# Two head inversions joined in one tensor, and input products cut into five pieces of 410 columns

### What does this kernel compute?

```python
outs, lses = [], []
for gi, (window, dilation) in enumerate(((128, 1), (512, 4), (2048, 16))):
    o, l = dilated_window_attention(q[:, :, gi], k[:, :, gi], v[:, :, gi], window, dilation)
    outs.append(o); lses.append(l)
mix = jax.nn.softmax(jnp.stack(lses), axis=0)
att = jnp.sum(mix[..., None] * jnp.stack(outs), axis=0)
y_att = (att * silu(g_att)) @ w_att_out
conv = causal_short_conv(c_c * h_c, conv_w)          # 3 taps
y_conv = ((b_c * conv) * silu(g_conv)) @ w_conv_out
merged = sigmoid(gate_c) * y_conv + sigmoid(gate_a) * y_att
out = layer_norm(ALPHA * x + merged @ w_o)
```

### Which lines change?

1. In the dilation-1 step, U is no longer added in place into `Uacc`. The denominators of both heads are added into the one 128-row tensor `rz` (`zadd`, directly after each head's P·V product), the sums into a 128-row `Uf` (`uadd`). In the next slice `uadd` of the first head comes ahead of the two mask products, that of the second behind them; in the last step both come at once. The logarithm and exponential then run once over 128 rows, not twice over 64, and so does the last product. The inversion comes after the first job of the next slice, the products at the slice's middle; the separate order for the fourth slice and for the first slice of a head pair is gone.
2. For the sets 2 to 7, h and c are computed in five pieces of 410 of the 2,050 columns, the two halo columns being the first; `xO` and its halo `xP` now lie in one tensor `xC`. No separate halo job is left there. The taps wait for all pieces that they read.
3. The convolution's bank order begins at bank 0, not at 4, and the two copies into banks 4 to 7 ahead of the output projection also wait for their own engine's last work on these banks.

```diff
+        xC = at("xC", o_x, [128, 8, TOK + 32], BF16)
+        xOk, xP = xC[:, :, 32:TOK + 32], xC[:, :, 30:32]
...
+            fifths = cc >= 2
+            def piece(i):
+                c0, n = 410 * i, 410
+                w = [("xO", w) for w in range(4) if c0 - 2 < 512 * w + 512 and c0 + n - 2 > 512 * w]
+                return xC[:, :, 30 + c0:30 + c0 + n], c0, n, w + ([] if i else ["xP"])
+            def h_fifth(i):
+                src, c0, n, nm = piece(i)
+                b = cmm(u, 0, src, n, nm)
+                S.add("act", lambda e: e.activation(out=hS[i % 2][:, 0:n], in_=ps[b][:, 0:n], func=AF.Copy), writes=[("hS", i % 2)], banks=[b])
+            def c_fifth(i):
+                src, c0, n, nm = piece(i)
+                b = cmm(u, 128, src, n, nm)
+                S.add("dve", lambda e: e.tensor_tensor(out=ch[:, c0:c0 + n], in0=ps[b][:, 0:n], in1=hS[i % 2][:, 0:n], op=ALU.mult),
+                      reads=[("hS", i % 2)], writes=[("chS", ci, HD[i])], banks=[b])
+            if fifths:
+                return [job(6.4, f, i) for i in range(5) for f in (h_fifth, c_fifth)]
...
-                zs = ((Uacc[64:128, 0, sl], rz[0:64, :], 0), (Uacc[0:64, 1, sl], rz[64:128, :], 1))
-                for (z, ro, h) in zs:
-                    S.add("act", lambda e, z=z: e.activation(out=z, in_=z, func=AF.Ln), ...)
-                    S.add("act", lambda e, z=z, ro=ro: e.activation(out=ro, in_=z, func=AF.Exp, scale=-1.0), ...)
+            def zadd(m, h, ub):
+                us, zs, sl = ROWS[h], ROWS[1 - h], slice(512 * m, 512 * (m + 1))
+                S.add("dve", lambda e: e.tensor_tensor(out=rz[us, :], in0=Uacc[zs, h, sl], in1=ps[ub][zs, :], op=ALU.add), ...)
+            def uadd(m, h, ub):
+                S.add("dve", lambda e: e.tensor_tensor(out=Uf[us, :], in0=Uacc[us, h, sl], in1=ps[ub][us, :], op=ALU.add), ...)
+            def invert():
+                S.add("act", lambda e: e.activation(out=rz[:, :], in_=rz[:, :], func=AF.Ln), reads=rzs, writes=rzs)
+                S.add("act", lambda e: e.activation(out=rz[:, :], in_=rz[:, :], func=AF.Exp, scale=-1.0), reads=rzs, writes=rzs)
...
-                for h in range(2):
-                    hs = slice(64 * h, 64 * h + 64)
-                    S.add("dve", lambda e, h=h, hs=hs: e.tensor_tensor(out=aT[hp][hs, sl], in0=Uacc[hs, h, sl], in1=rz[hs, :], op=ALU.mult), ...)
+                S.add("dve", lambda e: e.tensor_tensor(out=aT[hp][:, sl], in0=Uf[:, :], in1=rz[:, :], op=ALU.mult), ...)
...
             for jj in range(4):
                 qk(jj)
+                now, deferred[:] = list(deferred), []
+                for adds, _, _ in now:
+                    adds[0]()
                 for h in range(2):
                     softmax(jj, h)
-                mid = 0 if ui == 0 and jj == 0 else (len(chunks[jj]) + 1) // 2
-                for fn in chunks[jj][:mid]:
-                    fn()
-                late = ui == 2 and jj == 3 and s < 11
-                now, deferred[:] = list(deferred), []
-                if not late:
-                    for inv, _ in now:
-                        inv()
-                for fn in chunks[jj][mid:]:
-                    fn()
-                if late:
-                    for inv, _ in now:
-                        inv()
+                for adds, _, _ in now:
+                    adds[1]()
+                mid = (len(chunks[jj]) + 1) // 2
+                for i, fn in enumerate(chunks[jj]):
+                    if i == mid:
+                        for _, _, div in now:
+                            div()
+                    fn()
+                    if i == 0:
+                        for _, inv, _ in now:
+                            inv()
...
+                ubs.append(pv(jj, 1))
+                if ui != 2:
+                    uevac(jj, 1, ubs[1])
+                else:
+                    zadd(jj, 1, ubs[1])
+                    adds = [lambda jj=jj, h=h, ub=ubs[h]: uadd(jj, h, ub) for h in range(2)]
+                    if s == 11:
+                        for h in range(2):
+                            adds[h]()
+                        adds = [lambda: None] * 2
+                    deferred.append((adds, invert, lambda jj=jj: divide(jj)))
...
-        rot[0], rot[1] = [4, 5, 6, 7, 0, 1, 2, 3], 0
+        rot[0], rot[1] = [0, 1, 2, 3, 4, 5, 6, 7], 0
```

More of the change, by code:

```diff
@@ L53, in _slot, with add @@
         return key
-    def add(self, eng, fn, reads=(), writes=(), banks=(), dma=None, ndma=1):
+    def add(self, eng, fn, reads=(), writes=(), banks=(), dma=None, ndma=1, own=False):
         is_dma = dma is not None
@@ L80, in add @@
             t = self.bank_last.get(b)
-            if t is not None and t[2] != eng:
+            if t is not None and (own or t[2] != eng):
                 need(t, "bank")
@@ L234, in build @@
         wr = [at(f"wr{i}", o_wr + 4096 * i, [128, UW], BF16) for i in range(NW0)]
-        xOk = at("xO", take(32768), [128, 8, TOK], BF16)
-        xP = at("xP", take(32), [128, 8, 2], BF16)
+        o_x = take(8 * (TOK + 32) * 2)
+        xC = at("xC", o_x, [128, 8, TOK + 32], BF16)
+        xOk, xP = xC[:, :, 32:TOK + 32], xC[:, :, 30:32]
         o_xh = take(32768)
         xHk = at("xH", o_xh, [128, 8, TOK], BF16)
-        xO, xH = (t[:, :, :].rearrange("p k (w c) -> p w k c", c=512) for t in (xOk, xHk))
+        xO, xH = (t.rearrange("p k (w c) -> p w k c", c=512) for t in (xOk, xHk[:, :, :]))
         aT = [at(f"aT{i}", take(4096), [128, TOK], BF16) for i in range(3)]
@@ L263, in build @@
         mk = at("mk_bf", take(2048), [128, MKW], BF16)
+        Uf = at("Uf", take(2048), [128, 512], F32)
         assert top[0] <= 229344, top
@@ L279, in build @@
         ys = [at(f"ys{i}", o_xh + 4096 * i, [128, DM], F32) for i in range(3)]
-        o_x = o_xh - 32 - 32768
         ys.append(at("ys3", o_x, [128, DM], F32))
@@ L581, in s_job @@
                 S.add("act", lambda e: e.activation(out=sg[i][:, :], in_=ps[b][:, :], func=AF.Silu), writes=[("sg", i)], banks=[b])
-                cr, ac = [("chS", ci, d0), ("chS", ci, HD[w])], [("acc", i)]
+                cr, ac = [("chS", ci, HD[j]) for j in range(5) if 410 * j < d0 + 512 and 410 * j + 410 > d0 - 2], [("acc", i)]
+                if cc < 2:
+                    cr = [("chS", ci, d0), ("chS", ci, HD[w])]
                 S.add("act", lambda e: e.activation(out=acc[i][:, :], in_=ch[:, d0:d0 + 512], func=AF.Copy, scale=w2),
-                      reads=cr[0:1] + ["cst"], writes=ac)
+                      reads=cr + ["cst"], writes=ac)
                 for (o, wt) in ((1, w1), (2, w0)):
@@ L683, in uevac @@
                           reads=allu, writes=allu if d > 1 else [("Uacc", h, m)], banks=[ub])
-            def invert(m):
-                sl = slice(512 * m, 512 * (m + 1))
-                zs = ((Uacc[64:128, 0, sl], rz[0:64, :], 0), (Uacc[0:64, 1, sl], rz[64:128, :], 1))
-                for (z, ro, h) in zs:
[L690 to L693, removed]
+            ROWS = (slice(0, 64), slice(64, 128))
+            def zadd(m, h, ub):
+                us, zs, sl = ROWS[h], ROWS[1 - h], slice(512 * m, 512 * (m + 1))
+                S.add("dve", lambda e: e.tensor_tensor(out=rz[us, :], in0=Uacc[zs, h, sl], in1=ps[ub][zs, :], op=ALU.add),
+                      reads=[("Uacc", h, m)], writes=[("rz", h)], banks=[ub])
+            def uadd(m, h, ub):
+                us, sl = ROWS[h], slice(512 * m, 512 * (m + 1))
+                S.add("dve", lambda e: e.tensor_tensor(out=Uf[us, :], in0=Uacc[us, h, sl], in1=ps[ub][us, :], op=ALU.add),
+                      reads=[("Uacc", h, m)], writes=[("Uf", h)], banks=[ub])
+            rzs = [("rz", 0), ("rz", 1)]
+            def invert():
+                S.add("act", lambda e: e.activation(out=rz[:, :], in_=rz[:, :], func=AF.Ln), reads=rzs, writes=rzs)
+                S.add("act", lambda e: e.activation(out=rz[:, :], in_=rz[:, :], func=AF.Exp, scale=-1.0), reads=rzs, writes=rzs)
             def divide(m):
@@ L698, in divide @@
                 S.add("dve", lambda e: e.tensor_tensor(out=rz[:, :], in0=rz[:, :], in1=gatt[:, sl], op=ALU.mult),
-                      reads=[("rz", 0), ("rz", 1), ("gatt", m)], writes=[("rz", 0), ("rz", 1)])
-                for h in range(2):
-                    hs = slice(64 * h, 64 * h + 64)
-                    S.add("dve", lambda e, h=h, hs=hs: e.tensor_tensor(out=aT[hp][hs, sl], in0=Uacc[hs, h, sl], in1=rz[hs, :], op=ALU.mult),
-                          reads=[("Uacc", h, m), ("rz", h)], writes=[("aT", hp, h, m)])
+                      reads=rzs + [("gatt", m)], writes=rzs)
+                S.add("dve", lambda e: e.tensor_tensor(out=aT[hp][:, sl], in0=Uf[:, :], in1=rz[:, :], op=ALU.mult),
+                      reads=rzs + [("Uf", 0), ("Uf", 1)], writes=[("aT", hp, h, m) for h in range(2)])
             total = sum(c for c, _ in jobs)
@@ L712, in step @@
                 qk(jj)
+                now, deferred[:] = list(deferred), []
```

(45 more changed lines are left out.)

### Where does the old version spend its time?

How to read it: one execution, slowest core, us unless ns; L and a number is a source line. 1 busy time by engine, 2 the same in 40 slices (tenths; PEclk the granted TensorE clock), 3 DMA queues, 4 the chain that set the end, 5 groups by cost and what they waited for, 6 DMA issues and landing times.

```text
span 931.0 us, 15584 instructions; the slowest of 8 cores (929.3 to 931.0 us)
## 1 busy us (share of the span) xinstructions
PE 895.5 (96%) x5814; PEld 501.5 (54%) x5904; DVE 464.9 (50%) x670; ACT 371.3 (40%) x546; POOL 74.1 (8%) x86
## 2 busy tenths in 40 slices
PE   4999999999999999999999999999999999999995
PEld 2786765558585876455544444444444444444442
DVE  3233446645465544754575455544833333333686
ACT  0103348752556235856652222222322222222575
POOL 5000000000000000000000000000000000000266
PEclk9999999999999999999999999999999999999998
DMA  9996112111200212111222122112195222200384
GB/s 127 159 162 97 24 24 35 24 24 24 47 13 1 47 24 35 24 23 24 47 43 48 26 43 46 26 38 40 24 200 156 37 38 40 40 1 1 104 282 181
DMA packets 21674, 55.83 MB, mean 60 GB/s; under 512 B 1760, under 2 KB 9952, under 8 KB 21216
## 3 DMA queue, kind: packets, MB, share of 16 engines
q0 software_dynamic: 16560, 36.97, 25.1%
q1 hardware_dynamic: 4752, 17.33, 5.4%
q10 hardware_dynamic: 288, 0.52, 0.1%
HBM read 83.39 MB, written 8.39 MB: 99 GB/s over the span
## 4 chain that ended last, share of the span: by engine, by line
PE 92%; ACT 2%; issue 2%; DMA 1%; DVE 1%; POOL 0%; DVEq 0%; ACTq 0%; POOLq 0%
PE pp L434 85%; PE pp L661 4%; PE pp L633 3%; DMA xO<-xo 1%; ACT PT L639 1%; ACT Uacc L690 1%; DVE ys L854 0%; ACT rz L692 0%; DVE PT L648 0%; DVE ob L892 0%; ACT junk L871 0%; ACT KT L499 0%; DVE Uacc L680 0%; DVE sd L861 0%; DVE ob L912 0%
## 5 line engine op out<-in xcount | busy, mean ns | idle before, releaser
L434 PE MATMUL pp<-xO,wr 128*128 128x512 bf16 x2363 | 530.3, 379 | 5.5 <-issue 2.2
L434 PEld LDWEIGHTS pp<-xO,wr 128*128 128x128 bf16 x2432 | 234.9, 98 | 280.2 <-issue 3.2
L639 ACT ACTIVATE PT<-pp 128x1024 bf16<-128x1024 f32 x96 | 93.1, 1021 | 96.1 <-PE pp L633 96.0
L434 PE MATMUL pp<-wr,xO 128*128 128x256 bf16 x768 | 89.1, 277 | 13.9 <-DMA xO<-xo 12.8
L479 DVE CAST V<-pp 128x512 bf16<-128x512 f32 (+1 forms) x74 | 48.4, 655 | 90.2 <-PE pp L434 90.1
L434 PEld LDWEIGHTS pp<-wr,xO 128*128 128x128 bf16 x768 | 81.3, 120 | 20.8 <-issue 15.0
L345 POOL DMA_DIRECT2D wr<-ws x54 | 28.8, 534 | 754.5 <-PE pp L434 596.3
L682 DVE TENSOR_TENSOR Uacc<-Uacc,pp 128x512 f32<-128x512 f32 x64 | 53.4, 871 | 66.4 <-PE pp L661 62.8
L827 DVE TENSOR_TENSOR mS<-pp,gcS 128x512 f32<-128x512 f32 x32 | 22.1, 692 | 116.8 <-PE pp L434 116.8
L648 DVE TENSOR_TENSOR PT<-PT,mk_bf 128x1024 bf16<-128x1024 bf16 x96 | 65.3, 691 | 24.5 <-ACT PT L639 22.1
L499 ACT ACTIVATE KT<-pp 128x512 bf16<-128x512 f32 x72 | 40.9, 582 | 76.9 <-PE pp L434 76.8
(11 more groups left out here) (58 smaller groups left out, 660.7 us busy)
## 6 DMA issues: line engine op xcount, KB each, us to landing
wr<-ws POOLq DMA_DIRECT2D x42, 512.0 KB, 6.0
xt<-xtok SPq DMA_DIRECT2D x16, 512.0 KB, 6.9
out<-ob SPq DMA_DIRECT2D x15, 512.0 KB, 3.0
xH<-xh POOLq DMA_DIRECT2D x4, 1024.0 KB, 57.4
wr<-ws POOLq DMA_DIRECT2D x8, 384.0 KB, 5.9
xO<-xo POOLq DMA_DIRECT2D x4, 512.0 KB, 17.1
xO<-xo POOLq DMA_DIRECT2D x2, 1024.0 KB, 33.5
wo<-wo POOLq DMA_DIRECT2D x2, 1024.0 KB, 20.7
```

Of the source, the lines that this page charges most:

```text
L434: inst = e.matmul(ps[bank][:, c0:c0 + n], lhs[k], rhs[k], start=(k == 0), stop=(k == len(lhs) - 1))
L639: S.add("act", lambda e: e.activation(out=PT[h][:, :], in_=pp[h][:, :], func=AF.Exp), writes=[("PT", h)], banks=[2 * h, 2 * h + 1])
```

### How long did it take before?

| | before |
|---|---|
| time, median of 3 runs | 931.87 us (931.48 to 932.05) |
| the profiled execution: its time / span of its slowest core | 932.53 / 931.0 us |
| spans of the eight cores | 929.3 to 931.0 us |
| TensorE matmul busy | 895.5 us (96%) |
| TensorE weight loads busy | 501.5 us (54%), overlapping the matmuls |
| VectorE busy | 464.9 us (50%) |
| ScalarE busy | 371.3 us (40%) |
| GpSimd busy | 74.1 us (8%) |
| chain that ended last | TensorE 92%, ScalarE 2%, issue 2%, DMA 1%, VectorE 1% |

### What was predicted before the run?

TensorE was taken to bound the kernel almost throughout: 931.9 - 3.3 (attention waits) - 2.1 (convolution pieces) = 926.5, set at 926.8 us for small new waits; range 924.5 to 929.5 us.

### Did it help?

The edit saved 0.69% of the run time.

| | before | after |
|---|---|---|
| time, median of 4 runs | 931.96 us | 925.30 us |
| ratio, 95% interval | | 0.9931 (0.9915 to 0.9946) |
| the profiled execution: its time / span of its slowest core | 932.53 / 931.0 us | 925.24 / 923.3 us |
| TensorE matmul busy | 895.5 us (96%) | 898.1 us (97%) |
| VectorE busy | 464.9 us | 477.0 us |

The change takes 6.66 us off.

The account below looks back on a forecast made before the run.

Parts of the forecast that it names:

- TensorE bounds the kernel, so only its stream and its waits count: Whole kernel: a change counts only where it shortens TensorE's own stream or takes away one of its few waits.
- Two waits of 1.65 us for a K eviction will go: Attention, 150 to 490 us: both P·V waits for a late K eviction on ScalarE go, -3.3 us.
- VectorE has room for one more operation of 0.69 us a slice: Attention slices: VectorE gets one more 0.69 us operation a slice and has room for it.
- Pieces of 410 columns: Convolution input products: 80 matmuls at 0.174 us take 13.9 us, not 14.3; -0.35 us a set, -2.1 for six.
- The strongest way to end slower: Convolution: 410-column pieces off the 512-column grid cost as much as full matmuls, +18.5 us, about 947 us; slower 0.07.
- Up to half a microsecond of new waits: Whole kernel: small new waits may return half a microsecond, moving the forecast from 926.5 to 926.8 us.

### Why was the prediction right?

The prediction was 926.8 us (924.5 to 929.5), a gain of 5.1 us; measured were 925.30 us, a gain of 6.66 us (ratio 0.9931, 0.9915 to 0.9946). The main cause of the gain is that two stalls of TensorE in attention are gone, in which the P·V product waited for a PSUM bank that a late K eviction on ScalarE still held: 4.23 us between the first and the last P·V product. They sat in two places, where the division of a head pair falls into steps that have little but Q and K projections to hide it. The convolution pieces gave 2.07 us and the hand-over to the output projection 0.34 us; the sum is 6.64. The forecast's misses are 0.93 us on the stalls, 0.34 on the hand-over and 0.3 on new waits that did not come, all to the same side: none cancelled another.

- *TensorE bounds the kernel, so only its stream and its waits count.* Right. VectorE worked 12 us more and ScalarE 22 us less, and neither number is in the result.
- *Two waits of 1.65 us for a K eviction will go, because the inversions are halved and the exponentials and a first job come ahead of them: -3.3 us.* Right in mechanism, and both halves of the sentence are needed. With the order alone changed the kernel took 931.94 us (ratio 0.9999): the K waits went, and the next scores waited 1.4 us in each place for the last Q eviction, queued behind four inversions. With the inversions merged alone it took 933.06 us (1.0011): the masks on VectorE became late by 1.4 us in each place. From the other side: the whole change took 930.87 us with four inversions of 64 rows, and 930.12 us with the inversions at their old places and the products directly ahead of P·V, against 925.30. So the parts are not additive: against 932.1 us beside them the order alone gave 0.2 us, which is within the noise, and the merging alone cost 1.0, while taking either out of the whole costs 4.8 to 5.6 us. One part is not separated: the last product, joined from two operations of 64 rows into one of 128, is in the whole change and in neither of the partial ones, so how much of VectorE's room comes from it and how much from the placing is open.
- *The size of that term.* Mis-sized: 3.3 us forecast, 4.23 measured. The forecast took the one long wait in each place, 1.65 us, from the list of waits; each place lost 2.11 us. The stalled slice took 1.80 us longer than after, and the slice ahead of it another 0.30: there P·V started 0.15 us later behind the scores, and its 16 matmuls took 1.21 us, not 1.06. The list does not show gaps of this size, since a 512-column matmul's record of 0.38 us outlasts its turn of 0.216 by some 0.16 us and covers them. The distance between the same landmarks in two traces shows them.
- *VectorE has room for one more operation of 0.69 us a slice.* True of the result, but it was assumed, not worked out, so there was luck in it. In the kernel with the inversions merged alone, which has one more operation of 0.69 us a slice than the whole change, the additions and products put the masks 1.4 us late; in the whole change with the inversions at their old places and the products directly ahead of P·V the additions freed the banks up to 1.2 us late. In the slice ahead of the last one of the first place the whole change ends the last product 0.96 us after P·V starts, in the time in which VectorE waits for P·V anyway; with the other placing it ended 1.96 us after.
- *The order of U's additions around the masks* had no term of its own in the forecast, rightly. With both heads' U added at once the kernel took 925.86 us (0.9932), and TensorE's attention stretch was the same to 0.01 us. The second addition behind the masks holds that head's bank longer, which cost nothing in the whole change; with the inversions at their old places and the products directly ahead of P·V, P·V waited 0.7 us twice for that addition.
- *Pieces of 410 columns: 0.174 us each, 0.35 us a set, 2.1 us for six.* Right: 173.3 ns, 0.35 us (28.03 to 27.68 us a set), 2.07 us. The pieces alone, on the attention of before, shortened the same stretch by the same 2.07 us. The strongest way to end slower, that a piece off the 512-column grid costs as much as a full matmul, is refuted by the same number: 216 ns for 512 columns, 173.3 for 410.
- *Nothing was forecast for the hand-over to the output projection.* It gave 0.34 us. Before, the projection's first matmul wanted a bank that the last merge product but one had filled and that VectorE had still to read. With the convolution pieces alone, at the old bank order, the projection follows 0.86 us after the last merge product, not 1.21, so the six additional jobs are enough, which shift the banks of the last merge products. That the new bank order alone would do the same follows from the program, but was not run.
- *Up to half a microsecond of new waits, 0.3 in the sum.* None came.

The Trainium skill's page "PSUM — Partial Sum Buffer" says under "Engine vs sequencer instructions" that the queues of ScalarE and VectorE are strictly first in, first out. The traces agree: in the kernel with the order alone changed, a Q eviction started at 170.38, right behind the inversion that ended at 170.36, 1.8 us after the last matmul of its product had ended (168.55), and TensorE waited 1.37 us for it.

### What carries over to other kernels?

When a side engine stalls TensorE, write down the queue of both side engines from one TensorE landmark to the next, with durations, and look at each operation that TensorE will want next: evictions that free a bank, operands of the next product, masks. Taking one cause away moves the wait to the next late one, here from K eviction to Q eviction or to the masks at nearly its full size, so a part that is worth nothing alone, here the order, may be worth some 5 us beside the other. Measure such a change by undoing parts of the whole as well as by adding parts to the old kernel, and by distances between landmarks, not by the list of waits alone.

### What did the runs show of the hardware?

- A 410-column bf16 matmul with a weight load for each costs 173.3 ns back to back (sixteen in 2.77 us), 512 columns 216, 256 columns 109, and two columns 25 ns (sixteen in 0.40 us), at a granted clock of 1.00, the 2.4 GHz level. So tiny matmuls cost far more per column, which is all that the five pieces save. The pieces begin at multiples of 410 columns, and that cost nothing extra. By the Trainium skill's page "TensorE: Matmul & The Clock Gate", section "Wait — 56ns, not 53.3ns?", matmuls of N columns start N / 2.4 GHz plus about 2.5 ns apart at the high clock, and never less than about 25 ns; the trace agrees with both (410 / 2.4 + 2.5 = 173.3).
- ScalarE takes 0.63 us for 512 elements a row over 64 rows and 0.62 to 0.63 us over 128; VectorE takes 0.68 to 0.69 us for the f32 additions and products over either.
